# A small table's trip to DRAM and back moves from ScalarE's queue, early in the expert stage, to SyncE's queue, behind the last weight loads

## The chip, the cores and the metric

The kernel runs on one core of a Trainium2 chip. The metric is device time in microseconds (us), the median of the runs. Besides TensorE (PE; its weight loads are the rows PEld), VectorE (DVE), ScalarE (ACT) and GpSimd (POOL), the core has SyncE (SP), which computes nothing and only issues DMAs here. Every engine works through its own instructions in order; a `wait_ge` on a semaphore holds the engine and all that stands behind it. A DMA is issued by an engine's queue and signals a semaphore when it has landed.

## The reference

It is a decoder trunk of two residual layers over 256 tokens of 1024 features. Each layer is a mixer (attention and recurrent heads) and then a mixture of 64 experts, of which each token takes 8, beside one shared expert:

```python
hb = jax.nn.silu(xb @ w_gate[e]) * (xb @ w_up[e])
return y.at[tok].add((hb @ w_down[e]) * wt[:, None]), None
```

An expert is `w_gate` and `w_up` (1024 x 256 each) and `w_down` (256 x 1024), so 3 MB of float32 weights; all 64 are read in each layer.

## The kernel before

The expert stage of a layer is `output_and_experts`. It takes the experts two at a time, in 32 pairs (0 to 31); four pairs make a quad. Each expert has 64 slots for tokens. Pair p of TensorE is: the up product (`pe_up`, L363), the combination of the pair before into the output (`pe_combine`, L418), a transpose of the hidden values (L403), and the down product (`pe_down`, L426). ScalarE and VectorE drain the PSUM banks between them. The last pair of a quad also gathers the tokens for the next four pairs (`pe_gather`, L376). Pairs 4 to 27 stand in a hardware loop, the others are written out.

The weights go through two rings of four places, `w_up_ring` and `w_down_ring`. SyncE refills them in the order of the pairs (L462 to L465): `refill_up(p)` waits until the up product of pair p-2 is done and issues four loads of 1 MB, `refill_down(p)` waits until the down product of pair p-2 is done and issues two. After pair 31's loads SyncE reads the number of overflow passes, and in the first layer issues the loads of the odd layer's mixer (`odd_first_loads`, L1927 to L1934).

An expert may have more tokens than its 64 slots. VectorE therefore works out a small table of extra passes (L862 to L882, ready as `table_i` with semaphore `table_sb`, in the first layer at 254 us). Its element [0, 2] is the number of extra passes, `n_over`. Each engine must know it in a register, and `value_load` reads a register from DRAM. So the table makes a trip: it is stored to `overflow_table` in DRAM (`table_dram` when it is there), loaded back from there, copied to all 128 partitions, as `back_i` (`table_back` when landed), and every engine waits for `table_back` before its `value_load`. SyncE does so after its last refill (L467, L468), TensorE between pair 30 and pair 31 (L605, L606), ScalarE and VectorE after pair 31. Where the number is zero, as in the profiled execution, the extra passes are skipped.

In this version ScalarE issues the trip: the store after pair 0 (L710), the load back after pair 1 (L713).

Of the kernel before, what the change touches and what calls it, by code (L numbers as in the profile page):

```python
# [21 lines left out]
P = 128  # L22
# [15 lines left out]
MAX_OVER = 32  # L38
# [26 lines left out]
def semaphores(ctx, nc, prefix, names):  # L65


    made = {n: nc.alloc_semaphore(f"{prefix}_{n}") for n in names.split()}

    def clear():  # L70
        nc.clear_and_free_semaphores(list(made.values()))
        nc.all_engine_barrier()  # L72

    ctx.callback(clear)
    return named(**made)
# [173 lines left out]
def load_up(sp, k, d, layer, slot, e, sem):  # L249

    sp.dma_start(k.w_up[slot][:, 0:1].rearrange("p a k f -> p a (k f)"),
                 d.moe_w_gate[layer, bass.ds(e, 1)].rearrange("e (p k) f -> p e (k f)", k=KD)).then_inc(sem, 16)
    sp.dma_start(k.w_up[slot][:, 1:2].rearrange("p a k f -> p a (k f)"),
                 d.moe_w_up[layer, bass.ds(e, 1)].rearrange("e (p k) f -> p e (k f)", k=KD)).then_inc(sem, 16)


def load_down(sp, k, d, layer, slot, e, sem):
    sp.dma_start(k.w_down[slot][:], d.moe_w_down[layer, bass.ds(e, 1)].rearrange("e (j p) n -> p (e j) n", p=P)).then_inc(sem, 16)
# [13 lines left out]
def output_and_experts(nc, k, d, layer, x, chunks, out=None, fetch_next=None):  # L272
# [20 lines left out]
    s = semaphores(ctx, nc, f"moe{layer}", names)  # L293

    def sb(name, shape, dt=F32):
        return ctx.enter_context(nc.sbuf_tensor(f"moe{layer}_{name}", shape, dt))
# [46 lines left out]
    table_i = sb("table_i", [MAX_OVER, 4], I32)  # L343
    back_i = sb("back_i", [P, MAX_OVER, 4], I32)
# [91 lines left out]
    with nc.Block(no_gpsimd_drain=True) as block:  # L436
        @block.sync
        def _(sp):
            sp.dma_start(shared_w[:, 0], d.shared_w_gate[layer].rearrange("(p k) f -> p k f", k=KD)).then_inc(s.shared_w, 16)
            sp.dma_start(shared_w[:, 1], d.shared_w_up[layer].rearrange("(p k) f -> p k f", k=KD)).then_inc(s.shared_w, 16)  # L440
            for e in range(2, 4):
                load_down(sp, k, d, layer, e, e, dn[1])
            for e in range(2, 4):
                sp.wait_ge(s.mixed, 1 + e)
                load_up(sp, k, d, layer, e, e, gu[1])
            sp.dma_start(shared_wd, d.shared_w_down[layer].rearrange("(j p) n -> p j n", p=P)).then_inc(s.shared_wd, 16)
            sp.wait_ge(s.normed1, NT)
            for i, src in enumerate((d.ln2_g, d.ln2_b)):
                sp.dma_start(k.ln[:, i, :], src[layer:layer + 1].to_broadcast([P, D])).then_inc(s.tables, 16)


            def refill_up(p, i, par):
                sp.wait_ge(s.up, p - 1)
                for j in range(2):
                    load_up(sp, k, d, layer, 2 * par + j, 4 * i + 2 * par + j, gu[par])

            def refill_down(p, i, par):
                sp.wait_ge(s.down_b, p - 1)
                for j in range(2):
                    load_down(sp, k, d, layer, 2 * par + j, 4 * i + 2 * par + j, dn[par])  # L460

            with sp.Fori(1, PAIRS // 2) as i:  # L462
                for par in range(2):
                    refill_up(2 * i + par, i, par)
                    refill_down(2 * i + par, i, par)  # L465

            sp.wait_ge(s.table_back, 16)  # L467
            n_over = sp.value_load(k.over_dram[0:1, 2:3], min_val=0, max_val=MAX_OVER)  # L468
            with sp.If(n_over > 0):
                sp.wait_ge(s.combined, PAIRS)  # L470
                with sp.Fori(0, (n_over + 1) // 2) as i:
                    experts = [sp.value_load(k.over_dram[bass.ds(2 * i + j, 1), 0:1], min_val=0,
                                             max_val=N_EXP - 1) for j in range(2)]
                    sp.wait_ge(s.v_combined, i + 1)
                    for j, e in enumerate(experts):
                        load_up(sp, k, d, layer, 2 + j, e, s.v_load)
                        load_down(sp, k, d, layer, 2 + j, e, s.v_load)
            if fetch_next is not None:
                fetch_next(sp, s)
            if out is not None:  # L480
                for t in range(NT):
                    sp.wait_ge(s.normed, t + 1)
                    sp.dma_start(out[t * P:(t + 1) * P, :], k.x[:, t, :]).then_inc(s.stored, 16)
                sp.wait_ge(s.stored, 16 * NT)
# [159 lines left out]
        def _(act):  # L644
# [33 lines left out]
            def shared_silu(t):  # L678
                act.wait_ge(s.shared_up, t + 1)
                nc.scalar.activation(ssilu[:, t, :], k.psum[:, 1 + t, 0:FE], ACT.Silu).then_inc(s.shared_silu, 1)  # L680

            def take_selected(taken):
                for c in range(KD // 2):
                    act.wait_ge(s.gather_a, taken + c + 1)
                    nc.scalar.copy(xsel[:, 2 * c, :], k.psum[:, 4, :]).then_inc(s.xsel_a, 1)  # L685
# [3 lines left out]
            def pair(q, i, first=False, final=False):  # L689
                p = 4 * q + i  # L690
                act.wait_ge(s.up, p + 1)
                nc.scalar.activation(silu[:], up_ps[:, 0:FE], ACT.Silu).then_inc(s.silu, 1)  # L692
                if first and i == 0:
                    shared_silu(0)
                    shared_silu(1)
                if i == 3 and not final:
                    take_selected(4 * (q + 1))
                act.wait_ge(s.turned, p + 1)
                nc.scalar.copy(hT[:], turn_ps[:, 0:FE]).then_inc(s.turned_sb, 1)  # L699
                if i < 2:  # L700
                    act.wait_ge(s.match_turned, 2 * q + i + 1)
                    nc.scalar.copy(matchT[:, 2 * i:2 * i + 2, :].rearrange("p c t -> p (c t)"), k.psum[:, 5, :]).then_inc(s.matchT, 1)
                act.wait_ge(s.down_a, p + 1)
                nc.scalar.copy(high[:, 0:BANK], k.psum[:, 4, :]).then_inc(s.high_a, 1)  # L704
                act.wait_ge(s.down_b, p + 1)
                nc.scalar.copy(high[:, BANK:], turn_ps).then_inc(s.high_b, 1)  # L706

            pair(0, 0, first=True)
            act.wait_ge(s.table_sb, 1)
            act.dma_start(k.over_dram, table_i[:]).then_inc(s.table_dram, 16)  # L710
            pair(0, 1, first=True)
            act.wait_ge(s.table_dram, 16)
            act.dma_start(back_i[:].rearrange("p b c -> p (b c)"),  # L713
                          k.over_dram.rearrange("b c -> (b c)").unsqueeze(0).to_broadcast([P, MAX_OVER * 4])
                          ).then_inc(s.table_back, 16)
            for i in (2, 3):
                pair(0, i, first=True)
            with act.Fori(1, QUADS - 1) as q:
                for i in range(4):
# [1600 lines left out]
```

## Time and profile before

| | |
|---|---|
| median of 3 runs | 1418.76 us (1418.52 to 1419.01) |
| profiled execution, its own time | 1418.52 us |
| span of the profiled execution | 1416.8 us |
| TensorE busy | 1336.9 us, 94% |
| VectorE, ScalarE busy | 424.2 us, 317.4 us |
| DMA over the span | 446.24 MB, 315 GB/s |

The span is the time from the first to the last instruction of the profiled execution. A row of a timeline gives the start, the duration, the engine, the line and the operation. An engine's name with a q (SPq, ACTq, PEldq) is its sequencer, which issues DMAs and reads registers. "Us to landing" of a DMA is counted from its issue to the signal of its semaphore. In a table of windows the share of DMA is the mean busy share of the core's 16 DMA engines, and PEclk is TensorE's granted clock, where 1.00 is 2.4 GHz.

### The profile page before, as it was taken

The numbers are of one execution on the slowest core, as the hardware profiler recorded it, in microseconds if no ns is written. First come the engines' busy times: TensorE is split into PE (matmuls) and PEld (weight loads), VectorE is DVE, ScalarE is ACT, GpSimd is POOL, SyncE is SP. The second block draws the span as 40 slices with busy tenths as digits, with TensorE's granted clock in tenths as the row PEclk, the third lists the DMA queues.
The fourth block names the chain that finished last, engine by engine and source line by source line (L and its number), as shares of the span: only waits on it lengthen the run. The fifth ranks groups of instructions, "written<-read, shape, count | busy, mean of one in ns | idle before, by whom it ended". The sixth has DMA issues, their size and how long they took to land. (4 is left out here: it accounts for less than half of the span.)

```text
span 1416.8 us, 16559 instructions
## 1 busy us (share of the span) xinstructions
PE 1336.9 (94%) x6265; PEld 669.7 (47%) x6265; DVE 424.2 (30%) x897; ACT 317.4 (22%) x670; POOL 18.2 (1%) x92
## 2 busy tenths in 40 slices
PE   7897889999999999999979888999999999999996
PEld 5665855343434434344335554534344443434432
DVE  2465527221221212212134233722222121121213
ACT  2255223111111111111122231311121111211112
POOL 1001000000000000000000000000000000000000
PEclk9998999999999999999999998999999999999999
DMA  9205016699999999999974522579999999999992
GB/s 351 94 20 227 1 46 252 251 402 370 417 419 417 418 418 417 419 418 416 418 285 156 203 103 87 210 291 382 396 418 418 417 418 417 418 418 417 418 418 117
DMA packets 93651, 446.24 MB, mean 315 GB/s; under 512 B 9972, under 2 KB 12455, under 8 KB 60327
## 3 DMA queue, kind: packets, MB, share of 16 engines
q1 hardware_dynamic: 93222, 445.51, 78.2%
q8 instruction: 29, 0.48, 0.1%
q10 hardware_dynamic: 384, 0.13, 0.1%
q14 instruction: 16, 0.12, 0.0%
HBM read 444.57 MB, written 1.05 MB: 315 GB/s over the span
## 5 line engine op out<-in xcount | busy, mean ns | idle before, releaser
L363 PE MATMUL psum<-w_up_ring,moe_x_selected 128*64 128x512 f32 x2048 | 450.4, 592 | 0.0
L363 PEld LDWEIGHTS psum<-w_up_ring,moe_x_selected 128*64 128x64 f32 x2048 | 147.0, 137 | 291.2 <-issue 289.8
L426 PE MATMUL psum<-w_down_ring,moe_hT 128*64 128x512 f32 x1024 | 233.9, 598 | 0.9 <-ACT moe_hT L699 0.9
L889 DVE SCALAR_TENSOR_TENSOR moe_h<-moe_silu,moe_slot_gate,psum 128x256 f32<-128x256 f32 x64 | 30.7, 480 | 377.4 <-ACT moe_silu L692 377.4
L426 PEld LDWEIGHTS psum<-w_down_ring,moe_hT 128*64 128x64 f32 x1024 | 67.8, 136 | 134.5 <-issue 133.1
L692 ACT ACTIVATE moe_silu<-psum 128x256 f32<-128x256 f32 x64 | 24.7, 385 | 405.0 <-PE psum L363 405.0
L418 PE MATMUL psum<-moe_out_high,moe_matchT 128*128 128x512 f32 x256 | 113.9, 445 | 0.0
L907 DVE TENSOR_TENSOR moe_out_low<-psum,moe_out_high 128x512 fp32r<-128x512 f32 x64 | 44.2, 691 | 232.6 <-ACT moe_out_high L704 232.6
L376 PE MATMUL psum<-moe_match,moe_x_high 128*128 128x512 f32 x256 | 108.4, 424 | 0.0
L418 PE MATMUL psum<-moe_out_low,moe_matchT 128*128 128x512 f32 x256 | 101.2, 395 | 0.0
L376 PE MATMUL psum<-moe_match,moe_x_low 128*128 128x512 f32 x256 | 101.0, 395 | 0.0
L704 ACT CAST moe_out_high<-psum 128x512 fp32r<-128x512 f32 x64 | 37.5, 586 | 146.2 <-PE psum L426 146.2
L418 PEld LDWEIGHTS psum<-moe_out_high,moe_matchT 128*128 128x128 f32 x256 | 48.1, 188 | 44.8 <-issue 38.9
L838 DVE COPY moe_x_selected<-psum 128x512 f32<-128x512 f32 x64 | 44.3, 692 | 76.0 <-PE psum L376 76.0
L376 PEld LDWEIGHTS psum<-moe_match,moe_x_high 128*128 128x128 f32 x256 | 48.0, 187 | 37.2 <-DVE moe_x_selected L838 13.9
L1863 PE MATMUL psum<-w_up_ring,mixed_transposed 128*128 128x512 f32 x128 | 60.0, 626 | 4.5 <-PEq L72 4.5
L909 DVE TENSOR_TENSOR moe_out_low<-psum,moe_out_high 128x512 fp32r<-128x512 f32 x64 | 44.3, 692 | 65.6 <-ACT moe_out_high L706 65.6
L685 ACT COPY moe_x_selected<-psum 128x512 f32<-128x512 f32 x64 | 37.5, 587 | 91.1 <-PE psum L376 91.1
L706 ACT CAST moe_out_high<-psum 128x512 fp32r<-128x512 f32 x64 | 37.5, 586 | 72.4 <-PE psum L426 72.4
L376 PEld LDWEIGHTS psum<-moe_match,moe_x_low 128*128 128x128 f32 x256 | 48.2, 188 | 7.6 <-issue 0.5
L418 PEld LDWEIGHTS psum<-moe_out_low,moe_matchT 128*128 128x128 f32 x256 | 48.4, 189 | 6.3 <-issue 0.5
L1002 PE MATMUL psum<-x_transposed,w_up_ring 128*128 128x256 f32 x192 | 43.8, 391 | 4.5 <-PEq L72 3.7
(490 smaller groups left out, 1109.7 us busy)
## 6 DMA issues: line engine op xcount, KB each, us to landing
w_up_ring<-in_moe_w_gate SPq DMA_DIRECT2D x128, 1024.0 KB, 11.6
w_up_ring<-in_moe_w_up SPq DMA_DIRECT2D x128, 1024.0 KB, 13.6
w_down_ring<-in_moe_w_down SPq DMA_DIRECT2D x128, 1024.0 KB, 12.9
w_up_ring<-in_ev_w_in SPq DMA_DIRECT2D x4, 2048.0 KB, 12.1
w_up_ring<-in_od_w_in SPq DMA_DIRECT2D x4, 2048.0 KB, 11.9
w_up_ring<-in_ev_w_out SPq DMA_DIRECT2D x2, 2048.0 KB, 9.7
w_up_ring<-in_od_w_out SPq DMA_DIRECT2D x2, 2048.0 KB, 8.3
ln_gain_bias<-in_ln_g SPq DMA_DIRECT2D x4, 512.0 KB, 9.0
```

The lines of the kernel that those rows point to most:

```text
L363: last = nc.tensor.matmul(k.psum[e * SLOTS:(e + 1) * SLOTS, 6, :], xsel[:, kk, own:own + SLOTS], up_view(slots[e], kk), start=kk == 0, sto ...
L376: last = nc.tensor.matmul(k.psum[:, 4 + kk % 2, :], part[:, t, kk, :], match[:, t, :, :].rearrange("p e s -> p (e s)"), start=t == 0 and p ...
L418: last = nc.tensor.matmul(k.psum[:, 2 * t + half, :], matchT[:, i, t * P:(t + 1) * P], o[:, half * BANK:(half + 1) * BANK], start=begin an ...
L426: last = nc.tensor.matmul(k.psum[e * SLOTS:(e + 1) * SLOTS, bank, :], hT[:, j * P + e * SLOTS:j * P + (e + 1) * SLOTS], k.w_down[slots[e]] ...
L685: nc.scalar.copy(xsel[:, 2 * c, :], k.psum[:, 4, :]).then_inc(s.xsel_a, 1)
L704: nc.scalar.copy(high[:, 0:BANK], k.psum[:, 4, :]).then_inc(s.high_a, 1)
L706: nc.scalar.copy(high[:, BANK:], turn_ps).then_inc(s.high_b, 1)
L838: nc.vector.tensor_copy(xsel[:, 2 * c + 1, :], k.psum[:, 5, :]).then_inc(s.xsel_b, 1)
L907: nc.vector.tensor_tensor(low[:, 0:BANK], k.psum[:, 4, :], high[:, 0:BANK], ALU.subtract).then_inc(s.low_a, 1)
L909: nc.vector.tensor_tensor(low[:, BANK:], turn_ps, high[:, BANK:], ALU.subtract).then_inc(s.low_b, 1)
L1002: last = nc.tensor.matmul(place, w[:, kk, (c % GH) * P:(c % GH + 1) * P], k.xT[:, kk, :], start=kk == 0, stop=kk == KD - 1)
L1863: last = nc.tensor.matmul(k.psum[:, 2 * t + half, :], k.mixT[:, c, t * P:(t + 1) * P], columns_of(k, 2 + half)[:, c, :], start=begin and c ...
```

## The change

The store of the table and the load back are issued by SyncE instead of ScalarE. On SyncE they stand behind the refills of pair 31 and ahead of its own wait for `table_back`. Nothing else differs: the same two DMAs with the same semaphores, and the waits of TensorE, ScalarE and VectorE for `table_back` stay where they are.

```diff
@@ SyncE
                     refill_up(2 * i + par, i, par)
                     refill_down(2 * i + par, i, par)
 
+            sp.wait_ge(s.table_sb, 1)
+            sp.dma_start(k.over_dram, table_i[:]).then_inc(s.table_dram, 16)
+            sp.wait_ge(s.table_dram, 16)
+            sp.dma_start(back_i[:].rearrange("p b c -> p (b c)"),
+                         k.over_dram.rearrange("b c -> (b c)").unsqueeze(0).to_broadcast([P, MAX_OVER * 4])
+                         ).then_inc(s.table_back, 16)
             sp.wait_ge(s.table_back, 16)
             n_over = sp.value_load(k.over_dram[0:1, 2:3], min_val=0, max_val=MAX_OVER)
@@ ScalarE
-            pair(0, 0, first=True)
-            act.wait_ge(s.table_sb, 1)
-            act.dma_start(k.over_dram, table_i[:]).then_inc(s.table_dram, 16)
-            pair(0, 1, first=True)
-            act.wait_ge(s.table_dram, 16)
-            act.dma_start(back_i[:].rearrange("p b c -> p (b c)"),
-                          k.over_dram.rearrange("b c -> (b c)").unsqueeze(0).to_broadcast([P, MAX_OVER * 4])
-                          ).then_inc(s.table_back, 16)
-            for i in (2, 3):
+            for i in range(4):
                 pair(0, i, first=True)
```

SyncE at the end of the refill loop in the first layer, before. In these rows a semaphore bears the name of its first use in the program: evp_tap is `table_back`, evp_lat is `table_sb`, evp_g_psum is `table_dram`, gdn_o1 is `down_b`.

```order
L258 DMA w_down_ring<-in_moe_w_down 128x2x1024 [waits gdn_o1]
L258 DMA w_down_ring<-in_moe_w_down 128x2x1024
L462 REGISTER_ALU
L462 COMPARE_AND_BRANCH
L468 TENSOR_LOAD overflow_table [waits evp_tap]
```

The same place now:

```order
L258 DMA w_down_ring<-in_moe_w_down 128x2x1024 [waits gdn_o1]
L258 DMA w_down_ring<-in_moe_w_down 128x2x1024
L462 REGISTER_ALU
L462 COMPARE_AND_BRANCH
L468 DMA overflow_table<-moe_table_i 32x4 [waits evp_lat]
L470 DMA moe_back_i<-overflow_table 128x128 [waits evp_g_psum]
L474 TENSOR_LOAD overflow_table [waits evp_tap]
```

Two DMAs have come in between the last weight loads and the register load, the second of them with a wait for the first.

TensorE between pair 30 and pair 31 of the first layer, the same rows before and now but for the line number (now shown):

```order
L426 MATMUL psum<-w_down_ring,moe_hT 64x512 x7
L612 TENSOR_LOAD overflow_table [waits evp_tap]
L612 ISA x2
L363 MATMUL psum<-w_up_ring,moe_x_selected 64x512 [waits mla_masked,experts0_gu1]
L363 MATMUL psum<-w_up_ring,moe_x_selected 64x512 x15
```

Nothing moved here: the up product of pair 31 stands behind the register load, and that behind the wait for `table_back`.

## Rows read from the trace of the kernel before

**Rows 1.** The page: busy time by engine, and DMA in 40 slices
```profile
PE 1336.9 (94%) x6265; PEld 669.7 (47%) x6265; DVE 424.2 (30%) x897; ACT 317.4 (22%) x670; POOL 18.2 (1%) x92
PE   7897889999999999999979888999999999999996
DMA  9205016699999999999974522579999999999992
```

**Rows 2.** Instructions on overflow_table, both layers: count, ns min/median/max, first and last start
```profile
L710 ACTq DMA_DIRECT2D overflow_table<-moe_table_i x2: 397/397/397, 268.6 to 937.7; - x2
L713 ACTq DMA_DIRECT2D moe_back_i<-overflow_table x2: 387/388/388, 282.0 to 951.1; - x2
L468 SPq TENSOR_LOAD <-overflow_table x2: 726/734/743, 705.5 to 1374.6; - x2
L606 PEldq TENSOR_LOAD <-overflow_table x2: 577/650/723, 713.6 to 1382.6; - x2
```

**Rows 3.** Timeline of SP, second layer, 1360 to 1376 us
```profile
1368.93 0.38 SPq L253 DMA_DIRECT2D w_up_ring<-in_moe_w_up  x1
1373.45 0.90 SPq L258 DMA_DIRECT2D w_down_ring<-in_moe_w_down  x2
```

**Rows 4.** Timeline of PE, second layer, 1379 to 1387 us
```profile
1382.57 3.66 PE L426 MATMUL psum<-w_down_ring,moe_hT 128*64 128x512 f32 x16
1386.06 1.46 PE L363 MATMUL psum<-w_up_ring,moe_x_selected 128*64 128x512 f32 x6
```

**Rows 5.** Landing of w_down_ring issues at 1373 to 1375 us
```profile
DMA to landing us min/median/max: 14.8/15.8/16.8
```

**Rows 6.** Windows: length, busy PE PEld DVE ACT POOL, PEclk, DMA share, GB/s
```profile
1386.00:1388.00 2.00, 2.00 (x12) 0.72 (x10) 0.69 (x1) 0.59 (x1) 0.00 (x0) 1.00 1.03 412
1388.00:1389.00 1.00, 1.00 (x6) 0.29 (x4) 0.00 (x0) 0.00 (x0) 0.00 (x0) 1.00 0.78 299
1390.00:1391.00 1.00, 1.00 (x8) 0.35 (x6) 0.00 (x0) 0.00 (x0) 0.00 (x0) 1.00 0.02 8
```

**Rows 7.** DMA issues near 268.6, 282, 745 to 750, 793 us: KB, us to landing
```profile
overflow_table<-moe_table_i ACTq DMA_DIRECT2D x1, 0.5 KB, 3.1
...
moe_back_i<-overflow_table ACTq DMA_DIRECT2D x1, 64.0 KB, 8.3
...
od_m_gain<-in_mlstm_norm SPq DMA_DIRECT2D x1, 256.0 KB, 12.5
od_sinks<-in_swa_sinks SPq DMA_DIRECT2D x1, 4.0 KB, 10.5
...
router_w_sb<-in_router_w SPq DMA_DIRECT2D x1, 256.0 KB, 2.7
router_b_sb<-in_router_b SPq DMA_DIRECT2D x1, 32.0 KB, 4.6
```

**Rows 8.** Timeline of SP: starts of those issues
```profile
745.45 3.52 SPq L1968 DMA_DIRECT2D od_m_gain<-in_mlstm_norm  x1
749.01 0.50 SPq L1969 DMA_DIRECT2D od_sinks<-in_swa_sinks  x1
...
792.76 0.33 SPq L263 DMA_DIRECT2D router_w_sb<-in_router_w  x1
793.14 0.42 SPq L264 DMA_DIRECT2D router_b_sb<-in_router_b  x1
```

**Rows 9.** The page: DMA issues, KB each, median us to landing
```profile
out_x<-x_tokens SPq DMA_DIRECT2D x2, 512.0 KB, 2.6
```

**Rows 10.** Windows around TensorE's pause after the first layer, columns as in rows 6
```profile
740.00:741.00 1.00, 0.00 (x0) 0.00 (x0) 0.97 (x2) 0.00 (x0) 0.00 (x0) 0.92 0.00 0
741.00:742.00 1.00, 0.00 (x0) 0.00 (x0) 0.96 (x2) 0.00 (x0) 0.00 (x0) 0.50 0.00 0
746.00:747.00 1.00, 1.00 (x7) 1.00 (x6) 0.00 (x0) 0.59 (x1) 0.83 (x4) 0.50 0.91 293
747.00:748.00 1.00, 0.82 (x4) 0.44 (x3) 0.00 (x0) 0.73 (x2) 0.00 (x0) 0.66 1.06 412
748.00:749.00 1.00, 0.50 (x3) 0.25 (x4) 0.00 (x0) 0.98 (x2) 0.00 (x0) 1.00 1.04 403
```

**Rows 11.** Timelines of SP and PE at the end of the first layer
```profile
718.04 0.55 SPq L1931 DMA_DIRECT2D w_up_ring<-in_od_w_in  x1
721.71 2.36 SPq L1934 DMA_DIRECT2D w_down_ring<-in_od_w_in  x1
...
744.19 3.63 PE L230 MATMUL psum<-identity,x_tokens 128*128 128x128 f32 x16 [8.66 <-PEq L72]
748.50 7.07 PE L1995 MATMUL psum<-x_transposed,mlstm_gates_w 128*4 128x256 f32 x32 [0.68 <-ACT x_transposed L238]
755.50 7.17 PE L1941 MATMUL psum<-w_down_ring,x_transposed 128*128 128x256 f32 x32
```

## The prediction, made before the changed kernel ran

> **What bounds the kernel now.** Read first the busy shares and the slices [rows 1]: TensorE is busy 94% of the span, and through both expert stages its digit is 9; the DMA engines are as full there. So the expert stage has two resources near their limit at once, and TensorE is the one that sets the pace: in the timeline of TensorE at the seam of pairs 30 and 31 [rows 4] the up product of pair 31 starts at 1386.06 us, inside the 3.66 us that the down product of pair 30 takes from 1382.57, with no idle time named. Nothing is waited for at the one place where TensorE has a wait for `table_back`.
>
> Then ask where the table is at that moment. Its trip was issued at 268.6 and 282.0 us in the first layer and at 937.7 and 951.1 in the second [rows 2]; the register load of TensorE comes at 713.6 and 1382.6. The table has been in DRAM for over 400 us when it is wanted. Today the trip is free.
>
> Last, read what the new issuer is doing. SyncE's last weight load of the layer is the pair issued from 1373.45 us, 0.90 us for both [rows 3], and they land 14.8 and 16.8 us after issue [rows 5]. The second was issued at about 1373.9, so it lands at 1390.7. The windows [rows 6] say the same from the other side: the DMA engines are at 1.03 until 1388, 0.78 in the next microsecond, and 0.02 from 1390 to 1391. At 1374.4, when SyncE comes free, there are 14 to 16 us of weights queued ahead.
>
> **The change part by part.** The first layer has the same seam 669.0 us earlier (SyncE's register load at 705.5 against 1374.6 [rows 2]). I work in the second layer's times and double.
>
> (a) ScalarE loses two issues per layer, 0.397 and 0.388 us [rows 2]. They stand after a pair's last copy, when ScalarE has only the next pair's up product to wait for, 7 us of TensorE work. Worth 0, at most 4 x 0.4 = 1.6 us if that cover were absent.
>
> (b) SyncE stores the table at 1374.4. The store enters SyncE's queue behind 2 MB of down weights and what is left of pair 31's 4 MB of up weights. I take it that a queue works in order. The rows for it: `od_sinks`, 4 KB, issued on SyncE at 749.01, landed 10.5 us later, at 759.5; `od_m_gain`, issued ahead of it at 745.45, landed at 757.95 [rows 7, 8]. A transfer of 4 KB has no reason to take 10.5 us but the megabytes ahead of it, and it landed 1.55 us after its predecessor. `router_b`, behind `router_w`, landed at 793.14 + 4.6 = 797.7 against 792.76 + 2.7 = 795.5, that is 2.3 us after. So the store lands at 1390.7 plus a tail: nearest bounds 0 (with the weights) and 2.3 us. It is 0.5 KB with its engines already streaming; I take 1.0, so 1391.7.
>
> (c) SyncE issues the load back at 1391.8, now into an empty queue. On ScalarE's queue this load took 8.3 us with the DMA engines full [rows 7], a price that falls away with the traffic. Nearest rows without a full queue: the output, 512 KB, 2.6 us [rows 9]; `router_b`, a broadcast to 128 partitions, 4.6 us in one layer with other loads around; the table's own store at 268.6, 3.1 us [rows 7]. Bounds 2.6 and 4.6; I take 2.9, near the lower, because nothing shares the engines. `table_back` is complete at 1394.7.
>
> The Trainium skill (DMA: Bandwidth & Descriptors, section "Anatomy of one DMA", told for GpSimd's DMAs) gives a fixed cost of about 2.0 us, most of it the receipt of the write. With 64 KB it would make the load back about 2.2 us by an estimate from that page, 0.7 us a layer less than the 2.9 above. The smallest landing in the rows here is 2.6 us [rows 9], with 512 KB in it.
>
> (d) TensorE is held by its wait all that time; queued behind it are the register load and the whole of pair 31, and ScalarE, VectorE and the output wait for pair 31 in turn. After release comes the register load, 0.58 to 0.72 us [rows 2], and two small instructions and the dispatch, which no row isolates: between 0 and 0.6 us. I take 0.65 + 0.3. The up product of pair 31 then starts at 1395.65 instead of 1386.06: 9.6 us later. Pair 31's weights have landed by then, so nothing else is late.
>
> (e) The pause also costs clock. After the first layer TensorE stood idle for 8.66 us until 744.19 [rows 11], much like the pause here. Its granted clock fell from 1.00 to 0.50, 2.4 to 1.2 GHz, at about 740.8, in the pause, and was back at 747.7: 0.66 in the window 747 to 748, 1.00 in the next [rows 10]. That is 3.5 us of work at half speed, so 1.7 us lost. Bounds: 0, if the clock doesn't fall, and 1.8. I take 1.7.
>
> (f) In the first layer SyncE's next loads, for the odd layer's mixer, come later. Before, the first 2 MB load went out at 718.04 and the last at 721.71 [rows 11]. Now SyncE passes its own register load at about 1394.7 - 669.0 + 0.75 = 726.4 and the last load goes out near 729. It then has 5 MB in front of it or in it; at the 412 GB/s of rows 6 that is some 13 us, so all has landed by about 742. They are first used at 748.50 and 755.50 before [rows 11], and 11 us later now. Worth 0; the slack is over 17 us.
>
> Sum: 9.6 + 1.7 = 11.3 us per layer, 22.6 in both. The profiled execution took 1418.52 us, 1.7 us more than its span, and lies 0.24 us under the median. 1418.5 + 22.6 = 1441.1; I say 1441. With all low ends (tail 0, load 2.6, register load 0.6, so 8.0, and no loss of clock) it is 1434.5; with all high ends (2.3, 4.6, 1.3, so 12.9, and 1.8) it is 1447.9.
>
> **The rivals.**
>
> A. The store and the load back don't queue behind the weights; they share the engines with them, as the trip on ScalarE's queue did. For it: that trip took 3.1 us, and 8.3 us with the engines full [rows 7]. Against it: those two were issued on another queue, and the store met engines that had just run empty; `od_sinks` on SyncE's own queue did wait. Price: 1374.4 + 3.1 + 0.1 + 8.3 = 1385.9 for `table_back`, the up product at 1386.85, 0.8 us late, and with the up to 1.7 us of clock between 0.8 and 2.5 per layer: 1420.1 to 1423.5, middle 1422. The Trainium skill speaks for this case in one place (same page, "Issuing engines are not separate DMA queues": the engine that starts a DMA saves only issue time, since all run on the same 16 engines), and for my forecast in another (same page, "Queues, rings and completion order": SyncE and ScalarE each own one ring on every DMA engine, and a ring is consumed in order). The rows of `od_sinks` stand with the second.
>
> B. The other side, not slower: the trip overtakes the weights and each DMA costs what it does on quiet engines. 1374.4 + 3.1 + 0.1 + 2.9 = 1380.5. It decides at 1385.1, the last moment for `table_back` from which 0.95 us still reaches 1386.06. Then the two waits stay free, and at best ScalarE's four issues come back: 1416.9 to 1418.5. For it: a register load of SyncE from DRAM takes 0.73 us in the middle of the full traffic [rows 2], so small accesses can be quick. Against it: that is no queued DMA, and the same `od_sinks`.
>
> C. Slower than forecast: the late loads of (f) end up in front of the odd layer's first products, or the trip's tail is longer than any row shows. To matter in (f) they must land after 760, 18 us later than worked out. If the load back took the 8.3 us of the full engines even when they are empty, `table_back` would be at 1400.1: 5.4 us more per layer, 1452.
>
> **How the numbers follow.** Forecast 0.80, and its bounds from the sum are 1434 to 1448; A 0.09; B 0.05; C 0.06. With the forecast alone at 0.80 the range of 8 in 10 is that of its bounds, 1434 to 1448. A measurement of this kernel tells no change from about 0.2%, 2.8 us. Faster by more than that: only an unpriced gain, 0.01. Within: B and the lower part of A, 0.07. Slower: 0.92.
>
> **What would show it.** In the changed profile: the rows of the table stand on SPq at 1374.4 and about 1391.8, the store with some 17 us to landing, the load back with 2.5 to 3.5; TensorE's first L363 group of pair 31 has an idle time of 9 to 10 us before it in each layer, released by the load back, and a clock of 0.50 in the 3 us after it; the DMA share is near 0 in that pause; and all between the two seams is shifted, unchanged. The store landing after 3 to 4 us would make (b) wrong and leave A or B. If the pause is there and the clock stays at 1.00, (e) is wrong, and the time is near 1438. If TensorE pauses in one layer alone, the doubling is wrong.

## The result and the profile after

The changed kernel takes 1442.69 us (median of 4 runs, 1440.41 to 1446.32) against 1418.88 us (1418.52 to 1420.18, 4 runs) for the kernel before: ratio 1.0169, interval 1.0146 to 1.0192. It is slower, by 23.8 us at the median. The profiled execution took 1440.45 us, with a span of 1438.7, 21.9 us more than before's.

The page of the changed kernel, in the order of [rows 1]; at the end the share of the chain by engine and the group of up products:

```profile
PE 1345.1 (93%) x6265; PEld 672.7 (47%) x6265; DVE 424.6 (30%) x897; ACT 317.4 (22%) x670; POOL 18.2 (1%) x92
PE   7897889999999999999959879999999999999985
PEclk9998999999999999999989999999999999999997
DMA  9215025799999999999944522488999999999990
...
PE 35%; DMA 1%; DVE 1%; ACT 0%; issue 0%; SPq 0%; DVEq 0%
...
L363 PE MATMUL psum<-w_up_ring,moe_x_selected 128*64 128x512 f32 x2048 | 455.0, 597 | 16.4 <-issue 16.4
```

The same instructions ran, 6265 on PE and PEld. Three things are new. The up products have 16.4 us of idle time before them, in two pieces. PE's busy time is 8.2 us longer for the same work, 4.6 of it in the up products (455.0 us against 450.4). And DMA has a share in the chain that ended last. The digits fall in slice 21 (7 to 5), in slice 39 (9 to 8) and in the last one (6 to 5), where the two seams of pairs 30 and 31 lie.

The table, by its name, over both layers (columns as in [rows 2]), and the last lines of that answer:

```profile
L468 SPq DMA_DIRECT2D overflow_table<-moe_table_i x2: 345/346/347, 707.0 to 1385.8; - x2
L470 SPq DMA_DIRECT2D moe_back_i<-overflow_table x2: 343/346/349, 723.1 to 1401.6; - x2
L474 SPq TENSOR_LOAD <-overflow_table x2: 649/660/671, 726.0 to 1404.4; - x2
L612 PEldq TENSOR_LOAD <-overflow_table x2: 506/590/674, 726.0 to 1404.4; - x2
...
  PE psum L363: 16.4, 2
busy tenths in 40 slices 0000000000000000000000000000000000000000
DMA to landing us min/median/max: 2.8/9.3/16.1
```

The trip that left ScalarE at 268.6 and 937.7 us leaves SyncE at 707.0 and 1385.8. The first DMA takes 16.1 us (15.8 in the second layer), the second 2.8. "Who waited for it" names one party: the up product, twice, 16.4 us.

TensorE at the two seams (timeline of PE, with the idle time in brackets), answering [rows 4]; the last line is the kernel before, with the whole product of which [rows 4] shows the start:

```profile
715.01 3.65 PE L426 MATMUL psum<-w_down_ring,moe_hT 128*64 128x512 f32 x16
727.12 9.10 PE L363 MATMUL psum<-w_up_ring,moe_x_selected 128*64 128x512 f32 x32 [8.46 <-issue]
...
1393.82 3.65 PE L426 MATMUL psum<-w_down_ring,moe_hT 128*64 128x512 f32 x16
1405.38 9.59 PE L363 MATMUL psum<-w_up_ring,moe_x_selected 128*64 128x512 f32 x32 [7.91 <-issue]
...
1386.06 7.04 PE L363 MATMUL psum<-w_up_ring,moe_x_selected 128*64 128x512 f32 x32
```

Without a pause the up product starts 3.49 us after the down product's start (1382.57 to 1386.06 in [rows 4]). So here it is late by 727.12 - 715.01 - 3.49 = 8.62 us and by 1405.38 - 1393.82 - 3.49 = 8.07 us. The 32 products of pair 31 take 9.10 and 9.59 us. Before, at full clock, they took 7.04, so 2.06 and 2.55 us are lost to the clock; the windows below and the experiment that fills the pause bear this out. Together that is 10.7 and 10.6 us, 21.3 of the 21.9. That so little is left over is in part chance: two stages away from the seams differ by 1.2 us each, with opposite signs (see "One layer at a time").

Windows of the changed kernel in and after the pauses (columns as in [rows 6]; the last number but two is the granted clock):

```profile
720.00:721.00 1.00, 0.00 (x0) 0.00 (x0) 0.02 (x1) 0.00 (x0) 0.00 (x0) 0.99 0.79 308
721.00:722.00 1.00, 0.00 (x0) 0.00 (x0) 0.00 (x0) 0.00 (x0) 0.00 (x0) 0.50 0.29 119
730.00:731.00 1.00, 1.00 (x4) 0.27 (x2) 0.00 (x0) 0.00 (x0) 0.00 (x0) 0.50 0.84 135
731.00:732.00 1.00, 1.00 (x6) 0.32 (x4) 0.00 (x0) 0.00 (x0) 0.00 (x0) 0.89 0.97 365
1409.00:1410.00 1.00, 1.00 (x6) 0.36 (x4) 0.00 (x0) 0.00 (x0) 0.00 (x0) 0.50 0.00 0
1410.00:1411.00 1.00, 1.00 (x6) 0.23 (x4) 0.00 (x0) 0.00 (x0) 0.00 (x0) 0.77 0.00 0
```

Each row is one microsecond. The clock goes from 2.4 to 1.2 GHz inside the pause and is back some 4.1 us after TensorE resumes in the first layer (731.2 against 727.12) and some 5.1 us in the second (1410.5 against 1405.38). The DMA share falls in the pause, 0.79 and then 0.29: the weights have run out, and SyncE's next large loads follow only after the trip, from 727 us on.

### The profile page after: what moved, and what is told of

Its sections match the earlier page's. It is cut to its first block and busy times, and to the rows that moved or that the text cites. A ratio compares the mean times of both kernels' runs of the same rounds, so it can differ in the third digit from the quotient of the medians.

```text
span 1438.7 us, 16559 instructions
## 1 busy us (share of the span) xinstructions
PE 1345.1 (93%) x6265; PEld 672.7 (47%) x6265; DVE 424.6 (30%) x897; ACT 317.4 (22%) x670; POOL 18.2 (1%) x92
## 5 line engine op out<-in xcount | busy, mean ns | idle before, releaser
L363 PE MATMUL psum<-w_up_ring,moe_x_selected 128*64 128x512 f32 x2048 | 455.0, 597 | 16.4 <-issue 16.4
```

Source lines behind the costliest of these rows:

```text
L363: last = nc.tensor.matmul(k.psum[e * SLOTS:(e + 1) * SLOTS, 6, :], xsel[:, kk, own:own + SLOTS], up_view(slots[e], kk), start=kk == 0, sto ...
```

## The experiments

Theory, before the runs: the two DMAs of the table stand in SyncE's queue in order behind pair 31's weights; TensorE waits for them at its wait ahead of pair 31; the pause takes the clock with it. Rival: the table shares the 16 engines with the weights and the queue has nothing to do with it. Line numbers in the diffs are left out; they are against the changed kernel. Every kernel is compared with runs of the kernel before on the same chip: 1418.95 us in the first batch, 1419.3 in the second, 1418.27 in the third.

### The changed kernel once more

> The changed kernel once more, for a second profile and more times. Theory (the two DMAs stand in order behind SyncE's weight loads, and TensorE waits for them between pair 30 and pair 31): the same two pauses of 8 to 9 us, each followed by some 4 to 5 us at 0.50 of the clock, the store with 15.5 to 16.5 us to landing, 1440 to 1446 us. Rival (the wider spread of the changed kernel, 1440.4 to 1446.3, comes from the length of the pause): in this profile the store's landing or the pause differs by microseconds from 16.1 and 15.8, 8.6 and 8.1, and by as much as the times do.

Measured: 1442.32 us (1439.96 to 1445.12), ratio 1.016 (1.0137 to 1.0183), span 1443.3. The seams repeat: late 8.69 and 8.46 us, clock 2.40 and 2.45. So the wider spread of the times doesn't come from the length of the pause. Here the bracket has the releaser's name (timeline of PE, the changed kernel again):

```profile
1410.15 9.49 PE L363 MATMUL psum<-w_up_ring,moe_x_selected 128*64 128x512 f32 x32 [8.30 <-DMA moe_back_i<-overflow_table]
```

But the span is 4.6 us longer than that of the first profile, and the seams explain 0.7 of it. Most of the rest, 3.7 us, is in the mixer between the expert stages, taken up further below.

### The same late trip, issued on ScalarE's queue

```diff
-            # SyncE: store, wait and load back, after its refill loop
                 pair(QUADS - 1, i, final=True)
+                if i == 1:                      # ScalarE, after pair 29's last copy
+                    act.wait_ge(s.table_sb, 1)
+                    act.dma_start(k.over_dram, table_i[:]).then_inc(s.table_dram, 16)
+                    act.wait_ge(s.table_dram, 16)
+                    act.dma_start(back_i, k.over_dram to 128 partitions).then_inc(s.table_back, 16)
```

> The trip is issued as late as in the changed kernel, but by ScalarE, after its last copy of pair 29: store, wait, load back. Theory (it is the place behind the weights in SyncE's queue that costs): on ScalarE's own queue the trip shares the engines with the weights, about 3.7 + 8.3 us from 1374.4 (second layer of the kernel before), table_back at 1386.5, the up product of pair 31 late by 1.4 us and up to 2.5 us of clock lost: 1419 to 1427 us. Rival (it is the lateness alone, any queue would do): as the changed kernel, 1440 to 1446 us.

Measured: 1421.52 us (1419.1 to 1422.28), ratio 1.0015 (1.0006 to 1.0025). The DMA issues from 1375 to 1382 us of this kernel (KB each, median us to landing) and TensorE's next up product:

```profile
w_down_ring<-in_moe_w_down SPq DMA_DIRECT2D x2, 1024.0 KB, 15.9
moe_back_i<-overflow_table ACTq DMA_DIRECT2D x1, 64.0 KB, 6.9
overflow_table<-moe_table_i ACTq DMA_DIRECT2D x1, 0.5 KB, 5.3
...
1388.90 7.09 PE L363 MATMUL psum<-w_up_ring,moe_x_selected 128*64 128x512 f32 x32 [0.48 <-issue]
```

The table leaves within 1.5 us of the time at which the changed kernel sends it, while the same 2 MB stream. On the other queue it takes 5.3 + 6.9 us (6.0 + 6.6 in the first layer). TensorE is late by 1.18 us in the first layer and 0.65 in the second, with no loss of clock. So neither the lateness of the trip nor the load of the engines makes the 16 us; the place in SyncE's queue does. It also prices rival A rightly, as what another queue would give: forecast 3.1 + 8.3, measured 5.3 + 6.9, the same sum to within 1.2 us.

### Only the load back behind the weights

```diff
+            sp.wait_ge(s.table_sb, 1)           # SyncE, ahead of its refill loop
+            sp.dma_start(k.over_dram, table_i[:]).then_inc(s.table_dram, 16)
             with sp.Fori(1, PAIRS // 2) as i:
             ...
-            sp.wait_ge(s.table_sb, 1)
-            sp.dma_start(k.over_dram, table_i[:]).then_inc(s.table_dram, 16)
             sp.wait_ge(s.table_dram, 16)
```

> SyncE issues the store before the refill loop, where the kernel before has it nearly at the same time on ScalarE, and only the load back stays behind pair 31's weights. Theory (each DMA waits for all that stands ahead of it in the queue): the load back is now issued at 1374.4 and lands right behind the weights at 1390.7 to 1391.7, so the up product of pair 31 starts at about 1392, 6 us late, plus 2.3 us of clock: 8.3 us per layer, 1434 to 1437 us; only the second trip through the empty queue, some 2.8 us per layer, is saved. Rival (the 16 us are the store's own, a small write to DRAM under load): without the late store the load back takes 3 to 8 us and lands before 1385, no pause, 1418 to 1420 us.

Measured: 1434.98 us (1434.43 to 1435.73), ratio 1.0115 (1.0095 to 1.0135). The first layer's load back, and the up product (DMA issues and timeline of PE of this kernel):

```profile
moe_back_i<-overflow_table SPq DMA_DIRECT2D x1, 64.0 KB, 16.3
...
724.33 8.96 PE L363 MATMUL psum<-w_up_ring,moe_x_selected 128*64 128x512 f32 x32 [5.81 <-issue]
```

The load back took 2.8 us in the changed kernel, where the store had waited out the weights for it. Issued right behind the weights it takes 16.3 (16.2 in the second layer). Whichever DMA comes first pays for the queue. The pause is 2.7 and 2.8 us shorter than in the changed kernel of the same batch, the time that the second DMA then no longer adds: late 5.98 and 5.65 us, clock 1.92 and 2.09, sum 7.9 and 7.7.

### The wait moved, not the trip

```diff
-            pe.wait_ge(s.table_back, 16)
-            n_over = pe.value_load(k.over_dram[0:1, 2:3], min_val=0, max_val=MAX_OVER)
             pair(QUADS - 1, 3, final=True)
+            pe.wait_ge(s.table_back, 16)
+            n_over = pe.value_load(k.over_dram[0:1, 2:3], min_val=0, max_val=MAX_OVER)
```

> As the changed kernel, but TensorE's wait for table_back and its register load stand after pair 31 instead of before it. Theory (all of the cost is TensorE's pause ahead of pair 31): table_back completes about 4 us before TensorE comes to the wait, no pause, 1418.5 to 1421 us. Rival (the late DMAs cost something beyond the pause: SyncE's later loads for the odd layer, or the traffic): a remainder of more than 3 us, over 1422 us.

Measured: 1420.61 us (1418.91 to 1423.75), ratio 1.0015 (1.0003 to 1.0027), though the trip is as late as in the changed kernel. TensorE's second seam, and two register loads of the first layer (timeline of PE; instructions on the table from 726 to 735 us) of this kernel:

```profile
1387.21 1.03 PE L363 MATMUL psum<-w_up_ring,moe_x_selected 128*64 128x512 f32 x4
...
L723 ACTq TENSOR_LOAD <-overflow_table x1: 2402/2402/2402, 731.3 to 731.3; - x1
L918 DVEq TENSOR_LOAD <-overflow_table x1: 2434/2434/2434, 731.9 to 731.9; - x1
```

The pause is gone: the up product starts 3.48 us after the down product (from 1383.73). The 0.15% that are left are no more than what identical code shows further below. So the price sat at one wait, which stood ahead of pair 31's work though that work doesn't read the table. One thing is slower in the profile. The register loads of ScalarE and VectorE at the end of the first layer take 2.4 us each here, 0.99 and 0.81 us in the profile before, and the normalisation behind them idles 2.41 us where it idled 1.14. Why is not shown. SyncE's loads for the odd layer are under way beside them, but they were before too, with a DMA share of 1.06 from 730 to 732 us.

### The pause filled with work

```diff
+            for _ in range(36):
+                nc.tensor.matmul(k.psum[:, 5, :], k.ident_bf[:], match_bf..., start=True, stop=True)
             pe.wait_ge(s.table_back, 16)
```

> As the changed kernel, with 36 more matmuls of 128x512 bf16 on TensorE ahead of its wait for table_back, into a PSUM bank that is free there; nothing reads them. At 0.21 us each they fill 7.7 us of a pause of 8.1 to 8.6 us. Theory (the up product of pair 31 took 9.1 to 9.6 us instead of 7.04 because TensorE's clock had fallen in the idle pause): the product takes 7.0 to 7.1 us again and the time falls by 2.1 to 2.6 us per layer, to 1436 to 1439 us. Rival (the product is slow for another reason, for instance weights that land late): it still takes over 9 us, and the time stays at 1440 to 1446 us.

Measured: 1438.03 us (1437.0 to 1439.53), ratio 1.0138 (1.0117 to 1.0159). That is 4.3 us below the changed kernel's 1442.32; each against the kernel before of its own batch, it is 18.7 us instead of 23.4. The second seam of this kernel (timeline of PE):

```profile
1393.96 3.65 PE L426 MATMUL psum<-w_down_ring,moe_hT 128*64 128x512 f32 x16
1397.54 7.94 PE L612 MATMUL psum<-moe_match_bf,identity_bf 128*128 128x512 bf16 x36
1406.14 7.09 PE L363 MATMUL psum<-w_up_ring,moe_x_selected 128*64 128x512 f32 x32 [0.66 <-issue]
```

The up product starts no earlier (late 8.69 us), and takes 7.09 us instead of 9.49; the clock stays at 1.00. So the clock's part was a consequence of idleness, some 4.5 us over both layers, and the wait's part is the rest.

### One refill earlier

```diff
-            with sp.Fori(1, PAIRS // 2) as i:
+            with sp.Fori(1, PAIRS // 2 - 1) as i:
             ...
             # store, wait and load back on SyncE, as in the change
+            for par in range(2):
+                refill_up(PAIRS - 2 + par, PAIRS // 2 - 1, par)
+                refill_down(PAIRS - 2 + par, PAIRS // 2 - 1, par)
```

> SyncE makes the whole trip one step earlier, between the refills of pair 29 and those of pair 30. Theory (a trip on SyncE costs the drain of the queue, wherever it stands among the weight loads): in times of the kernel before, the store is issued at 1348.4 and lands behind pair 29's weights at about 1362, the load back at 1365; pair 30's up weights then go out 10 us late, and the DMA engines stand empty for 3 us. TensorE waits for weights before pair 30 and pair 31, 4 to 8 us per layer with the clock, 1427 to 1436 us, and no longer for the table. Rival (only the moment at which table_back completes matters, and that is now 20 us before TensorE asks): 1418.5 to 1420.5 us.

Measured: 1431.57 us (1429.32 to 1432.09), ratio 1.0088 (1.0067 to 1.0109). SyncE and TensorE of this kernel in the first layer (timelines):

```profile
681.84 0.35 SPq L468 DMA_DIRECT2D overflow_table<-moe_table_i  x1
694.09 0.35 SPq L470 DMA_DIRECT2D moe_back_i<-overflow_table  x1
694.48 0.43 SPq L251 DMA_DIRECT2D w_up_ring<-in_moe_w_gate  x1
...
708.96 8.69 PE L363 MATMUL psum<-w_up_ring,moe_x_selected 128*64 128x512 f32 x32 [2.31 <-DMA w_up_ring<-in_moe_w_up]
...
725.30 7.09 PE L363 MATMUL psum<-w_up_ring,moe_x_selected 128*64 128x512 f32 x32 [1.69 <-DMA w_up_ring<-in_moe_w_up]
```

And TensorE in the second layer:

```profile
1384.12 7.09 PE L363 MATMUL psum<-w_up_ring,moe_x_selected 128*64 128x512 f32 x32 [1.87 <-DMA w_up_ring<-in_moe_w_up]
...
1399.18 7.09 PE L363 MATMUL psum<-w_up_ring,moe_x_selected 128*64 128x512 f32 x32 [2.02 <-DMA w_up_ring<-in_moe_w_up]
```

Now the table is back in time, and SyncE's own wait for the store does the harm: the loads for pair 30 go out at 694.48, about 7 us late. TensorE starves for weights twice in each layer. In the first it is late by 2.47 us with 1.65 of clock, then by 1.85 us, 6.0 together. In the second it is late by 2.04 and 2.19 us with no loss of clock, 4.2 together. That is 10.2 of the 12.3 us at the median. The price of the late trip is turned into one of late weights.

### The whole trip on SyncE ahead of its loop

```diff
+            # store, wait and load back on SyncE, as in the change
             with sp.Fori(1, PAIRS // 2) as i:
```

> SyncE makes the whole trip before its refill loop, at 255 us in the first layer, when its queue is nearly empty and TensorE is in the up product of pair 0. Theory (SyncE's queue is no worse than ScalarE's when nothing stands in it): store 1.3 us, load back under 4 us, the first refill of the loop waits for pair 0 until 257.2 and goes out at most 0.5 us late; 1418.5 to 1420 us, no pause at either seam. Rival (the table on SyncE costs by itself, by delaying refills in a stage in which the DMA engines have no slack): 1421 us or more.

Measured: 1419.94 us (1416.17 to 1420.94), ratio 1.0003 (0.9991 to 1.0014). The answer on the table for this kernel:

```profile
L463 SPq DMA_DIRECT2D overflow_table<-moe_table_i x2: 325/326/328, 256.4 to 925.5; - x2
L465 SPq DMA_DIRECT2D moe_back_i<-overflow_table x2: 320/323/326, 257.7 to 928.6; - x2
...
DMA to landing us min/median/max: 1.3/3.1/4.6
```

On SyncE's queue, but where that queue is idle, the trip costs nothing that can be measured. The store took 1.3 us in the first layer and the load back 4.6, more than the 4 expected, and harmless, since nobody asks for the table before 707 us. It also gains nothing: ScalarE, relieved of its four issues, was not on the path.

### One layer at a time

```diff
+            if layer == 0:        # second layer alone: layer == 1
                 # store, wait and load back on SyncE; else on ScalarE, as before the change
```

> The trip is moved to SyncE in the first layer alone; in the second it stays on ScalarE, early. Theory (each layer pays for its own pause): half of the loss, 10.7 to 11 us, 1429 to 1431 us; TensorE pauses 8.6 us at the first seam and not at the second. Rival (the first layer pays more, since SyncE's loads for the odd layer are late there too): more than 13 us, over 1432 us.

Measured: 1434.4 us (1431.41 to 1435.34), ratio 1.0107 (1.0084 to 1.013): +15.1 us, where one seam shows 8.92 + 2.35 = 11.3. This doesn't fit two equal halves. The rival had the size, but its reason isn't seen: from the start of pair 31's up product to the start of the odd layer's mixer it is 29.46 us here with the 2.35 of clock in it, and 27.11 before, so nothing is lost there to late loads. The third batch, in 5 rounds, took each layer alone, both, and the kernel before against itself.

> The complement of the last experiment but two: the trip moves to SyncE in the second layer alone. Theory (each layer pays for its own pause, about 10.7 us by the two seams of the profile of the changed kernel, and what the first layer showed above that came from the clock in other stages): 10.5 to 12 us over the kernel before, and together with the first layer's the loss of the changed kernel. Rival (the first layer pays more, and the second less): under 9 us.

> The first layer alone once more, in five rounds. Theory (the 15 us of before were 11.3 us at the seam and 3 to 4 us of low clock in the mixer stages, which some executions have and others don't): 11 to 15 us over the kernel before, the seam again 11 us, and the rest of it in stages between the seams whose clock is at 0.50 for longer. Rival (a cost of the first layer that always comes): 15 us again, with the rest at the same place of the trace each time.

> The changed kernel a third time, on the same chip as the two halves. Theory: 22 to 24 us over the kernel before, the sum of the two halves within 2 us. Rival (the two layers' costs are not independent): the sum of the halves is off by more than 3 us.

> The kernel before, for a second profile. Theory (the mixer stages are now shorter and now longer by a few us because TensorE's clock falls in some executions and not in others, with the trip or without): the odd mixer's stage, 744.2 to 918.4 us in the first profile, has another length by 0.5 to 4 us, with other windows below 0.99 of the clock; the time within 0.2% of 1419 us. Rival (the kernel before is steady and only the pause unsettles the clock later): the same length within 0.2 us.

Measured, against 1418.27 us:

| kernel | median us | over before | ratio (interval) | seams in its profile |
|---|---|---|---|---|
| second layer alone | 1429.11 | 10.8 | 1.0073 (1.0059 to 1.0088) | 8.47 + 2.39 |
| first layer alone | 1432.70 | 14.4 | 1.0102 (1.0085 to 1.012) | 9.28 + 2.13 |
| both | 1444.64 | 26.4 | 1.0174 (1.0157 to 1.0192) | 8.82 + 2.35 and 8.71 + 2.40 |
| before, again | 1419.94 | 1.7 | 1.0011 (1.0001 to 1.002) | none |

The second layer costs what its seam shows. The first costs 3 us more than its seam (14.4 against 11.4), and some 4 in the second batch (15.1 against 11.3). The halves add up to 25.3, within 2 us of both together, 26.4, which is above the 22 to 24 expected. Identical code differs by 1.7 us, so differences of that size decide nothing here: that takes in the 0.15% of two experiments above.

Part of the first layer's extra lies where the change can't reach. GpSimd's first `moe_quad_gates` opens the first expert stage, and no edit alters anything that runs ahead of it. It stands, in the kernel before, before again, the changed kernel's first profile and both of the third batch (timelines of POOL), at:

```profile
249.33 0.23 POOL L756 COPY moe_quad_gates<-moe_gate_parts 128x48 bf16<-128x48 bf16 x1 [118.55 <-DVE moe_gate_parts L857]
248.90 0.23 POOL L756 COPY moe_quad_gates<-moe_gate_parts 128x48 bf16<-128x48 bf16 x1 [118.42 <-DVE moe_gate_parts L857]
250.55 0.22 POOL L754 COPY moe_quad_gates<-moe_gate_parts 128x48 bf16<-128x48 bf16 x1 [119.81 <-DVE moe_gate_parts L855]
252.05 0.22 POOL L754 COPY moe_quad_gates<-moe_gate_parts 128x48 bf16<-128x48 bf16 x1 [118.78 <-DVE moe_gate_parts L855]
```

Over the 14 profiles it lies between 248.9 and 252.05 us, and the two lowest are those of the kernel before. With the first layer alone it comes at 251.74 and 251.35, so 2.4 and 2.0 us of those profiles' surplus are there before any pause. Whether this is chance or comes with the changed code's place in memory, no run separates.

The next stretch runs from GpSimd's first clearing of `od_mkT` to its first `moe_quad_gates` behind that: the odd layer's mixer. Without a pause in the first layer it takes 173.0 to 174.3 us (6 profiles), and the kernel before, profiled twice, repeats to 0.1 us (174.25 and 174.18), where a difference of 0.5 to 4 was expected. With a pause, the filled one and the one for late weights among them, it takes 173.0 to 174.7 in five profiles, and 176.7 in three: the changed kernel again, the first layer alone of the second batch, and both of the third. The first layer alone of the third batch has 173.1, so its extra isn't there. The windows of the changed kernel again (ahead of the dots) and of its first profile (behind them), columns as in [rows 6]:

```profile
828.00:832.00 4.00, 3.87 (x25) 2.95 (x26) 1.62 (x9) 1.17 (x2) 0.00 (x0) 0.58 1.04 401
892.00:896.00 4.00, 3.93 (x6) 1.73 (x7) 0.12 (x2) 0.20 (x1) 0.00 (x0) 0.60 0.77 256
...
828.00:832.00 4.00, 3.63 (x28) 2.87 (x29) 1.71 (x5) 0.95 (x2) 0.00 (x0) 1.00 0.99 379
892.00:896.00 4.00, 4.00 (x11) 1.82 (x10) 1.38 (x2) 0.00 (x0) 0.00 (x0) 1.00 1.01 422
```

The same code stands once at a clock of 0.6 and once at 1.00. But such a dip needs no pause at the seam. The kernel before has the second of the two at the same work, and the kernel with its pause filled has one at the place of the first, although its clock stayed at 1.00 at the seam (windows of the kernel before, then of the filled pause):

```profile
876.00:880.00 4.00, 3.36 (x5) 1.48 (x6) 0.12 (x2) 0.20 (x1) 0.00 (x0) 0.67 0.59 188
...
827.00:831.00 4.00, 4.00 (x23) 2.96 (x23) 0.96 (x3) 0.58 (x1) 0.00 (x0) 0.57 0.86 325
```

In windows of 4 us counted from the start of this mixer the 14 profiles show four patterns of dips, and its length goes with them: 173.0 us (five profiles), 173.7 to 174.3 (four), about 174.6 (two) and 176.7 (three). The shortest is that of the changed kernel's first profile and also of two kernels without a pause, the late trip on ScalarE and the wait moved. Only profiles with a pause have the longest, three of eight, none of six without; that is suggestive and no more. What picks the pattern stays open.

## Why the prediction was right or wrong, point by point

The sign, the size and the range held: 1441 was forecast, in 1434 to 1448, and 1442.69 measured. Two terms of the sum were off in opposite directions, and the surplus outside the seams had no term.

- **(a) ScalarE's issues, 0.** Held: with the trip on SyncE ahead of its loop the time is that of before.
- **(b) The store waits out the weights.** The mechanism held, and is shown by the other queue (5.3 and 6.0 us for the store instead of 16) and by the load back (16.3 us in the store's place, 2.8 after it). The tail was too large: 1.0 us forecast, some 0.2 measured. In the second layer the store landed at 1385.80 + 15.8 = 1401.6. The later of the two weight loads, which the timeline shows as one group of 0.90 us from 1384.69, landed 16.2 us after an issue at about 1385.2, at 1401.4. The `router_b` row that set the upper bound had a broadcast to 128 partitions in it. In this profile the weights also landed about half a microsecond earlier in the second layer, measured from the down product, than the row of before said.
- **(c) The load back, 2.9 us.** Measured 2.8 in both layers. The sentence on the Trainium skill (DMA: Bandwidth & Descriptors, "Anatomy of one DMA") gave 2.2 by estimate; the trace stands with the row of `out_x` at 2.6 rather than with that.
- **(d) The wait on TensorE, 9.6 us late.** Measured 8.07 to 8.82 in the changed kernel's three profiles (with the kernels of one layer, up to 9.28). Landing to first product was 1405.38 - 1404.4 = 1.0 us against 0.95. The difference is mainly that of (b). Moving only the wait took the pause away, so the place of the price was named rightly.
- **(e) The clock, 1.7 us, bounds 0 to 1.8.** This step failed in size: 2.06 to 2.55, outside its bounds. Its source was [rows 10], where the clock was back 3.5 us after TensorE resumed; here it took 4.1 and 5.1 us. I had read one instance as if it were the upper bound. The mechanism held: filled with work, the pause left the clock at 1.00 and gave 4.3 to 4.6 us back.
- **(f) SyncE's late loads, 0.** Held for the loads: they went out from 727.15 us on, and the gate product that uses them again idled only 0.68 us, for ScalarE, as in [rows 11]. What I had not looked at is other instructions that run beside that traffic: the register loads at the layer's end (2.4 us where 0.8 to 1.0 stood, with the wait moved), though the traffic as their cause is not shown.
- **The doubling.** Held for the seams: 10.7 and 10.6 us, against 11.3 forecast. It failed for the kernel: the median cost of the first layer was 14.4 and 15.1 us, that of the second 10.8. The prediction had no term for what happens away from the seams, and took all between them to be shifted, unchanged. Some of the 23.8 to 26.4 us at the median lies there: in the profile of both, 2.7 us ahead of the first expert stage and 2.4 in the odd mixer. That 1441 came so close to 1442.69 is in part luck: the seams alone would give 1418.5 + 21.3 = 1439.8.

Of the rivals, A described another queue (1421.5 us, shown by experiment), not this one. The Trainium skill has a sentence on each side (DMA: Bandwidth & Descriptors): by "Issuing engines are not separate DMA queues" the issuing engine saves only issue time, which would have made the two equal. By "Queues, rings and completion order" each ring is consumed in order, and on this kernel 16.1 and 15.8 us for the store on one ring stand against 6.0 and 5.3 on the other, so the trace agrees with the second. B fell with the same rows. C's 8.3 us for the load back didn't come (2.8 us on quiet engines), nor did a wait for the late loads.

## What to carry to other kernels

In these runs a small DMA was as late as what its queue held ahead of it. Put it on a queue that is empty, or issue it before the stream begins, and put the wait for it where its data is first read. When such a pause is priced, add the slow clock after it, and allow more than one earlier instance shows. In a chain of two small DMAs only the first paid for the queue, but where the queue's own engine waited between them, the stream behind it starved. And before a surplus is put down to a change, look for the part of it that lies ahead of the change.

## What was not expected of the hardware

- After a pause of 8 us the granted clock stayed at 0.50 for 4.1 to 5.1 us of full work, longer than the 3.5 us of [rows 10]; after 5.5 to 5.8 us of pause the loss was still 1.9 to 2.1 us. After 2.31 us of waiting for weights it was 1.65 us in one place, while waits of 1.69, 1.87 and 2.02 us in the same kernel cost no clock.
- The register loads of the changed kernel took 0.47 to 0.96 us, and two of the first layer with the wait moved 2.4 us. SyncE's, with the weights in full flow before, took 0.73 us [rows 2], so the share of the engines alone doesn't tell it.
- A 0.5 KB store right behind 2 MB on its queue landed some 0.2 us after them.
- In the odd mixer the granted clock falls to about 0.6 under work that ran at 1.00 in another profile, and it does so in four patterns over the 14 profiles, with a pause at the seam and without one. The longest pattern made the mixer 3.7 us longer than in the changed kernel's first profile and 2.4 longer than before; no cause was found.
